# Six staging slots for the weights on the even cores, and another order of the products in the last step

**Profile.** The page is one execution under the profiler, slowest core; times in us unless marked ns, Lnnn a source line. Parts: engine busy times, 40 slices in busy tenths (PEclk is TensorE's granted clock), DMA queues, the critical chain, the costliest instruction groups (busy, mean ns, idle before and its releaser), DMA issues.

```text
span 641.3 us, 15997 instructions; the slowest of 8 cores (629.4 to 641.3 us)
## 1 busy us (share of the span) xinstructions
PE 581.0 (91%) x5027; PEld 353.8 (55%) x5027; DVE 491.5 (77%) x974; ACT 408.8 (64%) x728; POOL 277.0 (43%) x306
## 2 busy tenths in 40 slices
PE   2363988999999999999999999999999999999972
PEld 1242555666666666666666666666666666666530
DVE  3942466788888888888888888888888888888864
ACT  6346477766666666666666666666666666666632
POOL 4220433354444444444444444444444444444231
PEclk9878888999999999999999999999999999999987
DMA  7688834233323322333333333333333333400002
GB/s 265 178 274 256 289 118 147 71 132 111 112 112 118 111 115 117 114 116 117 117 115 118 115 116 117 116 115 118 116 115 117 116 117 116 166 34 35 35 33 104
DMA packets 25003, 80.53 MB, mean 126 GB/s; under 512 B 3280, under 2 KB 3792, under 8 KB 24912
## 3 DMA queue, kind: packets, MB, share of 16 engines
q1 hardware_dynamic: 24912, 79.42, 35.2%
HBM read 61.59 MB, written 17.83 MB: 124 GB/s over the span
## 4 chain that ended last, share of the span: by engine, by line
PE 87%; DVE 3%; DMA 3%; issue 3%; ACT 1%; SPq 1%; POOL 0%; DVEq 0%; ACTq 0%; POOLq 0%
PE ps L416 39%; PE ps L661 18%; PE ps L422 13%; DMA wstage<-w_r 3%; PE ps L597 3%; PE ps L618 3%; PE ps L546 2%; PE ps L463 1%; PE ps L607 1%; PE ps L512 1%; PE ps L639 1%; PE ps L632 1%; PE ps L629 1%; PE ps L569 1%; PE ps L451 1%
## 5 line engine op out<-in xcount | busy, mean ns | idle before, releaser
L416 PE MATMUL ps<-Wb,hT 128*128 128x512 bf16 (+1 forms) x848 | 195.9, 382 | 15.5 <-ACT Wb L768 7.7
L1406 POOL TENSOR_TENSOR gns<-gns,neghalf 128x4 f32<-128x4 f32 x34 | 34.6, 1018 | 290.4 <-DVE gns L1174 290.4
L416 PEld LDWEIGHTS ps<-Wb,hT 128*128 128x128 bf16 x848 | 81.4, 100 | 100.2 <-issue 19.9
L661 PE MATMUL ps<-Wo,mixT 128*128 128x512 bf16 x544 | 124.8, 383 | 1.6 <-ACT mixT L950 0.9
L830 ACT ACTIVATE PT<-ps,negC 128x1024 bf16<-128x1024 f32 x68 | 75.4, 1108 | 48.1 <-PE ps L597 48.1
L422 PEld LDWEIGHTS ps<-hT,Wa 128*128 128x128 bf16 x1368 | 80.5, 101 | 15.6 <-issue 15.5
L422 PE MATMUL ps<-hT,Wa 128*128 128x128 bf16 x1368 | 86.2, 224 | 1.8 <-DVE gate L1090 1.5
L416 PE MATMUL ps<-Wa,hT 128*128 128x128 bf16 (+1 forms) x552 | 86.0, 299 | 0.3 <-DVE Mk L1081 0.3
L661 PEld LDWEIGHTS ps<-Wo,mixT 128*128 128x128 bf16 x544 | 52.1, 99 | 59.1 <-issue 4.1
L824 ACT ACTIVATE gate<-ps,rst 128x512 f32<-128x512 f32 x68 | 46.6, 687 | 58.8 <-PE ps L416 58.8
L1398 POOL TENSOR_SCALAR_AFFINE_SELECT PT<-PT 128x1024 bf16<-128x1024 bf16 x67 | 74.0, 1104 | 3.1 <-ACT PT L830 3.1
(11 more groups left out here) (133 smaller groups left out, 954.7 us busy)
## 6 DMA issues: line engine op xcount, KB each, us to landing
xs<-x_all SPq DMA_DIRECT2D x34, 512.0 KB, 3.6
out<-yy SPq DMA_DIRECT2D x32, 512.0 KB, 2.8
wstage<-w_r SPq DMA_DIRECT2D x16, 640.0 KB, 5.9
xT<-x_t SPq DMA_DIRECT2D x17, 512.0 KB, 4.5
tb<-tabs SPq DMA_DIRECT2D x34, 256.0 KB, 4.7
hh<-x_t SPq DMA_DIRECT2D x17, 512.0 KB, 4.6
wstage<-w_o SPq DMA_DIRECT2D x8, 512.0 KB, 5.7
wstage<-w_k SPq DMA_DIRECT2D x2, 512.0 KB, 4.5
```

The costliest lines, as they stand in the source:

```text
L416: last = e.matmul(out, lhsT=hT[c % 2][:, kb * 128:(kb + 1) * 128], rhs=W[:, kb, w0:w0 + n], start=(kb == 0), stop=(kb == 7))
L661: last = e.matmul(banks[half], lhsT=mixT[m % 2][:, kb * 128:(kb + 1) * 128], rhs=Wo[:, kb, half * 512:(half + 1) * 512], start=(kb == 0), ...
```

**Starting point.**

- Time, median of 3 runs: 644.34 us (642.72 to 677.22)
- The profiled execution's own time: 642.86 us
- Span of the profiled cores: 629.4 to 641.3 us
- Spans of the even cores 0, 2, 4, 6: 640.7, 639.7, 641.3, 640.0 us
- Spans of the odd cores 1, 3, 5, 7: 630.9, 634.8, 629.4, 631.7 us
- TensorE busy, core 4: 581.0 us (91%)
- VectorE, ScalarE, GpSimd busy, core 4: 491.5, 408.8, 277.0 us
- Issue to landing of a w_r piece, median: 5.9 us

**Computes.**

```python
h = rmsnorm(x, norm_g)
aq, ak, av, az, rq, rk, rv, rz = split(h @ w_in)            # 1024 x 2816
a = sliding_window_attention(aq, ak, av, sinks) * silu(az)  # 8 heads of 64, window 128
# retention, chunks of 128, 4 heads, after rotation of q and k
o_inner = einsum(q @ k.T * decay_in, v)
state   = state * chunk_decay + einsum(k, v, k_dec)
o       = groupnorm(o_inner + q @ state * q_dec) * gn_g
x   = x + concat([a, o * silu(rz)]) @ w_out                 # 1024 x 1024
out = rmsnorm(x, final_g)
```

**Change tried.** On the even cores the first 18 pieces of weights go round six slots; three of them lie in the bytes of `Wo`, which is written later. From piece 18 on (w_o) the three old slots are used alone. The load of the second own chunk's transposed rows goes behind the last piece of w_r; ScalarE casts pieces 10 to 12 ahead of the evictions of the first projection; VectorE keeps two `vmean` buffers and centres piece kb-1 while piece kb is summed. In the last step of all cores TensorE takes the output product of chunk NM-3 ahead of the retention scores, and both halves of the last transposes ahead of both parts of the last product; VectorE takes `finish(NM-4)` later and `residual(NM-1)` ahead of `finish(NM-2)`.

```diff
--- before.py
+++ after.py
@@ -46,7 +46,7 @@
 
 SEMS = (
 
-    [f"xl{i}" for i in range(NX)] + [f"tl{i}" for i in range(NTB)] + [f"ws{i}" for i in range(NST)]
+    [f"xl{i}" for i in range(NX)] + [f"tl{i}" for i in range(NTB)] + [f"ws{i}" for i in range(2 * NST)]
     + ["xt0", "xt1", "st0", "st1", "sl0", "sl1", "ident", "gcol", "cs0", "cs1", "cs2",
        "cs3", "cs4", "dkt", "late0", "late1", "late2", "late3", "late4", "late5"]
 
@@ -112,10 +112,11 @@
 
     Wa = sb("Wa", [128, 8, WA], BF16)
     Wb = sb("Wb", [128, 8, WB], BF16)
-    Wo = sb("Wo", [128, 8, D], BF16)
+    Wo_all = sb("Wo", [128, 8 * D], BF16)
+    Wo = Wo_all[:, :].rearrange("p (k d) -> p k d", k=8)
     g_col = sb("g_col_s", [128, 8], F32)
     gh_col = sb("gh_col_s", [128, 8], F32)
-    vmean = sb("vmean", [128, 4], F32)
+    vmean = slots("vmean", 2, [128, 4], F32)
     fg_rep = sb("fg_rep_s", [128, D], F32)
     gn_col = sb("gn_col_s", [128, 8], F32)
     sinks = sb("sinks_s", [128, 8], F32)
@@ -187,6 +188,9 @@
         NT = NP + NM
         LONG = NP > 8
         PIECES = SPREAD if LONG else AT_ONCE
+        stages = list(wstage)
+        if not LONG:
+            stages += [Wo_all[:, :].bitcast(F32)[:, i * WP:(i + 1) * WP] for i in range(NST)]
 
 
         ring = PT[0] + [mixT[0]] + hm + mix + [mixT[1]]
@@ -256,7 +260,13 @@
 
         def w_piece(n):
 
-            return wstage[n % NST], s[f"ws{n % NST}"], 16 * (n // NST + 1)
+            i = n % len(stages) if n < 18 else n % NST
+            uses = n // len(stages) if n < 18 else 18 // len(stages) + (n - 18) // NST
+            return stages[i], s[f"ws{i}"], 16 * (uses + 1)
+
+        def w_before(n):
+
+            return n - (len(stages) if n < 18 + NST else NST)
 
 
         def sp_program(e):
@@ -274,8 +284,8 @@
 
             def load_w(n):
                 st, q, _ = w_piece(n)
-                if n >= NST:
-                    free_stage(n - NST)
+                if w_before(n) >= 0:
+                    free_stage(w_before(n))
                 if n < 2:
                     e.dma_start(out=st[:, 0:1024], in_=wk_d[:, n * 1024:(n + 1) * 1024]).then_inc(q, 16)
                 elif n < 18:
@@ -358,9 +368,9 @@
                 load_masks()
                 for n in range(10, 13):
                     load_w(n)
-                load_xT(NP + 1)
                 for n in range(13, 18):
                     load_w(n)
+                load_xT(NP + 1)
             if LONG:
                 load_masks()
             load_x(NP + 2)
@@ -709,16 +719,16 @@
                     output(t - 2, out_banks)
             m = NM - 1
             scores(m)
+            output(m - 2, (ring_bank(0), ring_bank(1)))
             retention_scores(m)
             mix_transposes(m - 1, ring_bank(6))
-            output(m - 2, (ring_bank(0), ring_bank(1)))
             values(m)
             retention_out(m)
             output(m - 1, out_banks)
             x, y = pairs(m)
             last_transposes(0, bank[x + 1])
+            last_transposes(1, bank[x])
             output(m, (bank[y], bank[y + 1]), 0, 4)
-            last_transposes(1, bank[x])
             output(m, (bank[y], bank[y + 1]), 4, 8)
 
 
@@ -770,6 +780,8 @@
             def cast_out(kb):
                 st, q, v = w_piece(18 + kb)
                 w.wait_ge(q, v)
+                if kb == 0:
+                    w.wait_ge(s["wv"], 8)
                 if kb < 4:
                     e.activation(out=Wo[:, kb, :], in_=st[:, 0:D], func=AF.Copy).then_inc(s["wo"], 1)
                 else:
@@ -887,21 +899,21 @@
                 for n in range(2 + NP, 10):
                     cast_rest(n)
                 square_x(NP + 1)
+                for n in range(10, 13):
+                    cast_rest(n)
             w.wait_ge(s["akav_p"], 1)
             evict_values(NP - 1, bank[2])
             square_queries(0)
             evict_values(NP, ring_bank(1))
-            if not LONG:
-                cast_rest(10)
             evict_rv(0)
-            cast_rest(14 if LONG else 11)
+            cast_rest(14 if LONG else 13)
             for i in range(2):
                 w.wait_ge(s["g"], NP)
                 e.activation(out=Gbf[:, 2 * i * 512:(2 * i + 1) * 512], in_=bank[3 + 2 * i], func=AF.Copy).then_inc(s["gbf_a"], 1)
-            cast_rest(15 if LONG else 12)
+            cast_rest(15 if LONG else 14)
             w.wait_ge(s["gt"], 2)
             e.activation(out=GT[:, 1024:2048], in_=bank[4].bitcast(BF16)[:, 0:1024], func=AF.Copy).then_inc(s["gte_a"], 1)
-            for n in range(16 if LONG else 13, 18):
+            for n in range(16 if LONG else 15, 18):
                 cast_rest(n)
             exponentials(0, 0)
             sink(0)
@@ -995,27 +1007,30 @@
             def value_sum(kb):
                 col, v, q, n = value_parts(kb)
                 w.wait_ge(q, n)
-                if kb >= 1:
-                    w.wait_ge(s["wv"], kb)
-                e.tensor_reduce(out=vmean[:], in_=v, axis=AX.X, op=ALU.add).then_inc(s["rvsum"], 1)
+                if kb >= 2:
+                    w.wait_ge(s["wv"], kb - 1)
+                e.tensor_reduce(out=vmean[kb % 2][:], in_=v, axis=AX.X, op=ALU.add).then_inc(s["rvsum"], 1)
 
             def value_mean(kb):
                 w.wait_ge(s["gs"], 1)
                 w.wait_ge(s["rvsum"], kb + 1)
-                e.tensor_scalar(out=vmean[:], in0=vmean[:], scalar1=g_col[:, kb:kb + 1], scalar2=1.0 / 128, op0=ALU.mult,
+                e.tensor_scalar(out=vmean[kb % 2][:], in0=vmean[kb % 2][:], scalar1=g_col[:, kb:kb + 1], scalar2=1.0 / 128, op0=ALU.mult,
                                 op1=ALU.mult).then_inc(s["rvmean"], 1)
 
             def centred_values(kb):
                 col, v, _, _ = value_parts(kb)
                 w.wait_ge(s["rvmean"], kb + 1)
                 e.scalar_tensor_tensor(out=Wa[:, kb, 0:512].rearrange("p (h e) -> p h e", h=4), in0=v, scalar=col,
-                                       in1=vmean[:].unsqueeze(2).to_broadcast([128, 4, 128]), op0=ALU.mult,
+                                       in1=vmean[kb % 2][:].unsqueeze(2).to_broadcast([128, 4, 128]), op0=ALU.mult,
                                        op1=ALU.subtract).then_inc(s["wv"], 1)
 
             def values(kb):
                 value_sum(kb)
+                if kb > 0:
+                    centred_values(kb - 1)
                 value_mean(kb)
-                centred_values(kb)
+                if kb == 7:
+                    centred_values(kb)
 
             def rotation_products(n, b, t3, u4, w4):
 
@@ -1308,7 +1323,6 @@
                 retention_mix(t)
             t = NM - 1
             causal_scores(t)
-            finish(t - 3)
             denominator(t)
             inverse(t)
             gate_weights(t)
@@ -1317,13 +1331,14 @@
             gated_retention(t)
             residual(t - 2)
             retention_mix(t)
-            residual(t - 1)
             w.wait_ge(s["mt"], NM + 1)
             w.wait_ge(s["o1"], NM - 2)
             e.tensor_copy(out=mixT[t % 2][:, 512:1024], in_=bank[pairs(t)[0]].bitcast(BF16)[:, 512:1024]).then_inc(s["mixTf"], 1)
+            residual(t - 1)
+            finish(t - 3)
             finish(t - 2)
+            residual(t)
             finish(t - 1)
-            residual(t)
             finish(t)
```

**Estimate beforehand.** Weights bound the even cores' start, and the odd cores cap the gain: 634.8 - 4 + about 0.5 = 631.3 us, against 641.3 - 6.3 - 4 = 631 for even cores; with 1.6 between span and time, 632.9 us, range 629.0 to 638.0.

**Effect.** The kernel now needs 1.3% less time.

The changed kernel takes 634.41 us (633.83 to 635.47, four runs) against 643.53 for four runs of the kernel before; the ratio is 0.9866, 95% interval 0.984 to 0.9891: 1.3% faster. In some executions, whatever the kernel, a pair of cores or a whole die shows a lower granted clock and ends later, so the medians over even and over odd cores used further down take only the pairs whose odd core kept a mean granted clock of 0.983 or more.

| Spans, us | Core 0 | 2 | 4 | 6 | 1 | 3 | 5 | 7 |
|---|---|---|---|---|---|---|---|---|
| Before | 640.7 | 639.7 | 641.3 | 640.0 | 630.9 | 634.8 | 629.4 | 631.7 |
| After | 626.0 | 627.9 | 627.4 | 625.4 | 632.3 | 630.9 | 630.8 | 633.9 |

A forecast was written before the change was run, and what follows sets the result against it.

The forecast's parts named there:

- the odd cores capping the gain: End of the kernel: even cores fall to 631 us, the slowest odd core to 631.3, so the odd cores set the time.
- Last step, 4 us on all cores: Last step on TensorE and VectorE: filled or removed waits and VectorE's late residual give 4 us on all cores.
- The four waits that the forecast counted: TensorE's last step: chunk NM-3's product fills waits of 1.20 and 1.50 us; 0.89 and 0.68 around the last product go.
- Front of the even cores, 6.3 us: Start of the even cores: the queries' product starts near 57.5 us instead of 63.86, a gain of 6.3 us.
- How the start of that product was reached: Even cores' early loads: six slots near 275 GB/s win about 5.5 us, a moved load 1.9; last cast near 55.5.
- Earlier casts cost 1 us: ScalarE on even cores: casting pieces 10 to 12 earlier holds back the first evictions, priced at 1 us.
- Odd cores lose 0.5 us to the even cores' loads: Odd cores, early: even cores take more of the memory's rate, costing the slowest odd core about 0.5 us.
- the large loss it named: Odd cores' prefix: the even cores' denser loads starve it by 16 us or more over the first 80 us.
- The slowest odd core, 634.8 us before: End of the slowest odd core: from 634.8 us, less 4, plus about 0.5, it ends at 631.3 us.
- The way to the other side: Odd cores' prefix starved by 16 us or more, kernel ends at 659 us; slower by over 2% had chance 0.04.

**Why the prediction was right, and which of its steps were not.**

The forecast was 632.9 us, with the odd cores capping the gain; measured were 634.4 us, set by an odd core. The main cause of the measured gain is that the even cores, which used to end last at 641.6 us in the median, now end at 626.8, so that the odd cores at 631.5 decide. With the front of the change alone (six slots, the moved load, the earlier casts, two `vmean` buffers) the even cores ended 10.1 us earlier and the odd ones 5.7 later; with the new last step alone they ended 4.8 and 4.0 us earlier. Summed, that is 14.9 us less and 1.7 more, against 14.8 less and 0.8 more measured with both. That the odd cores would cap the gain was right; that the forecast came within about 1.5 us is in part luck, as a loss put too low stood beside a start put too high.

**Last step, 4 us on all cores: right.** The output product of the third-last chunk moved into waits of 1.20 and 1.50 us, and the last product became one piece. Alone, together with VectorE's new order, it gave 4.8 us on even and 4.0 on odd cores. The four waits that the forecast counted are 4.27 us in sum; a new one of 1.07 us stands ahead of the last product, and on core 7 TensorE's work from the last scores to the last product shrank by 3.0 us (17.9 to 14.9) of the 3.6 that this core gained there. A term not named in the forecast helps on some cores: behind the waits that product took 5.30 us on four of the eight cores (granted clock 0.68 on core 4) and 3.62 on the other four (1.00 on core 7), and with work ahead of it 3.63 on all. The same waits were thus followed by the lower clock on some cores and not on others.

**Front of the even cores, 6.3 us: too small.** With the front alone they gained 10.1. The start of the queries' product, 24 matmuls that need the last pieces of weights, was forecast at 57.5 us and came at 56.73 on core 4 (54.40 to 57.11 on the four), so this point was about right; but they then took 5.35 us instead of 7.70, since the wait of 7.74 us ahead of them was gone and with it the stretch at the lower of the two clock levels (1.2 against 2.4 GHz; granted clock 0.69 before, 1.00 after). At the next chunk's projection the gain stood at 9.5 us (73.28 to 63.80). It did not move the time, as the odd cores end last.

The Trainium skill, "TensorE: Matmul & The Clock Gate", section "Part 1: The HAM clock gate (the "warmup" mystery)", says that the clock gate is half closed by default and that activity opens it. This case's traces agree: the same 24 matmuls take 7.41 to 8.07 us on the four even cores behind a wait of about 7.7 us, 7.03 to 7.90 behind one of 3.60, and 5.34 or 5.35 behind one of 1.09 or none.

**How the start of that product was reached: right number, wrong way.** The forecast took 275 GB/s for the rate that six slots give, and from it had the last piece of weights land late, with its cast done near 55.5 us. (By its own terms, 63.9 less 5.5 and 1.9, that is 56.5, and only with this do its 57.5 come out.) The core read at 318 and 338 GB/s, and the last of the 16 pieces was asked for by 38.4 us instead of 55.9. The casts still ended at 56.1 us, because the last three stand in ScalarE's order behind the eviction of the first state, which came at 51.35 us. That this equals the forecast is chance.

**Earlier casts cost 1 us: wrong as put.** They made TensorE wait 4.71 us for the squares of the keys. With ScalarE's casts of pieces 10 to 12 put back behind the first evictions, the product started 3.1 us earlier on core 2, but had to wait 3.60 us for five casts in a row, ran 7.90 us instead of 5.35, and the even cores ended where they did (626.5 against 626.8 us). With six slots the order of these casts is free here.

**Odd cores lose 0.5 us to the even cores' loads: the step that failed.** They lose 4.7 us with the whole change (626.7 us with the new last step alone, 631.5 with all of it), and 5.7 with its front alone. With three slots on the even cores, and all else of the change kept, the odd cores end at 626.8 us instead of 631.5; in the records of 16 to 32 us an odd core reads at 392 GB/s with three slots and at 315 with six, while its neighbour goes from 176 to 337. With four slots the neighbour reads at 206 to 218 there, the odd cores still at 392 to 395, and they end at 627.6. The DMA engines of the odd core are full in all these cases. From the kernel before to the changed one its waits for rows of x on ScalarE grew from 9.8 to 17.1 us over the first 132 us, and the start of its last chunk's scores moved 5.8 us. The forecast gave no row for its 0.5 us, though it said that the odd cores' prefix runs on loads; for the large loss it named, it found far too little contention in the early stretches. They did show some: in the kernel before, core 7 read at 393 GB/s from 16 to 32 us, beside 177, and at 325 in the next stretch, beside 279, with its engines full in both (1.02 and 0.97).

The two cores 6 and 7 read 570 GB/s together from 16 to 32 us before and 652 after: the pair gained 82 GB/s, so about half of the even core's 160 more came from the odd one. The Trainium skill, "HBM Reference", section "Specifications (TRN2)", says that two cores share a domain's bandwidth, that each gets about 358 GB/s when both stream, and that one alone can draw about 425. The traces agree in kind, with 393 beside a half idle neighbour and 315 beside a busy one, though 315 and 337 together are less than twice 358, and the measured rates decide; that the shares are formed between neighbours and not over the whole chip, no run here shows.

**The slowest odd core, 634.8 us before: a high start.** The sum took it from one execution. In the seven executions of the kernel before in which all four odd cores kept a mean granted clock of 0.983 or more, the slowest of them ended at 631.6 to 633.3 us, 632.9 in the median; 1.7 us of the 634.8 is that core's slow product at the end (5.30 instead of 3.62 us). In the changed kernel the slowest ends at 632.0 to 633.9 us, 632.7 in the median. The start was thus about 2 us too high, which made up for nearly half of the 4.2 us of loss that was left out. Over the medians of all odd cores the measured terms do add up: 630.7 - 4.0 + 4.7 is 631.4, and 631.5 was measured.

**The way to the other side,** odd cores starved by 16 us or more and an end at 659 us, has the right mechanism at a size more than three times too large (4.7 us measured). Its sum does not come out either: 634.8 - 4 + 16 + 1.6 is 648.4 us, and 659 would need a loss of 27.

**What to carry to other kernels.**

When one group of cores is to read faster, look at the rates of its neighbours in the same stretch: here a core whose DMA engines were full gave up time, and it was the one that ended last afterwards. The trace of the kernel before can hold the price already, in a stretch where both groups read hard. Size such a gain by both groups: here a fourth slot cost the odd cores 0.8 us (hardly clear of the scatter) and gave the even ones 5.4, and the fifth and sixth cost 3.9 and gave 6.2. When a wait on TensorE goes, add what the clock gives back behind it; when only part of a wait goes, ask whether the clock will fall all the same. And take the start of a sum from several executions, as the slowest core of one can be high by 2 us.

**What the runs showed of the hardware.**

DMA engines with a busy share of 1.0 do not have one rate: core 7, with the same program of loads, read at 393 GB/s and at 315 from 16 to 32 us, by what the other cores read. In time to landing that is 9.6 us and 11.8 in the median for 512 KB of x over its first 110 us. And a wait on TensorE can be dearer than its length: behind 3.60 us the same 24 matmuls took 7.03 to 7.90 us on the four even cores, and with three slots 7.01 and 7.02 behind 2.62 and 2.82 us, but 5.34 behind 1.60 us or less.
